# Moving the last output stores of a mixture-of-experts step from SyncE's queue to GpSimd's

## The edit

The five stores of the finished tiles leave SyncE's stream and stand at the end of GpSimd's stream, behind its ten gathers. They count on the semaphore `out_stored`, which GpSimd's four earlier stores of the recurrent state already brought to 64, and GpSimd waits for 64 + 80. The semaphore `y_final` is gone.

```diff
-        comb_s comb_v comb_rs fin_ready y_final act_chain dve_chain pool_chain""".split()
+        comb_s comb_v comb_rs fin_ready act_chain dve_chain pool_chain""".split()
...
     @block.sync
...
                 sp.wait_ge(S[done], used)
                 sp.dma_start(dst, src).then_inc(full, 16)
-        for t in range(NT):
-            sp.wait_ge(S["fin_ready"], t + 1)
-            dst = a["out_p"][0] if t == 0 else a["out_s"][0, (t - 1) * P:t * P, :]
-            sp.dma_start(dst, fin[t]).then_inc(S["y_final"], 16)
-        sp.wait_ge(S["y_final"], 16 * NT)
 
     @block.gpsimd
...
                 pool.indirect_dma_start(ypair[t][:, c, :], None, y_dram,
                                         bass.IndirectOffsetOnAxis(ap=slot_i[:, c, t:t + 1], axis=0))\
                     .then_inc(comb_gather[t], 16)
+        for t in range(NT):
+            pool.wait_ge(S["fin_ready"], t + 1)
+            dst = a["out_p"][0] if t == 0 else a["out_s"][0, (t - 1) * P:t * P, :]
+            pool.dma_start(dst, fin[t]).then_inc(S["out_stored"], 16)
+        pool.wait_ge(S["out_stored"], 64 + 16 * NT)
```

## The program it belongs to

```python
def hier_moe(x, p):
    ...
    gates = jnp.sum(jax.nn.one_hot(expert_ids, N_EXPERTS, dtype=jnp.float32) * w_sel[..., None], axis=1)
    hg = jnp.einsum('td,edf->tef', xt, p['w_gate'])
    hu = jnp.einsum('td,edf->tef', xt, p['w_up'])
    act = jax.nn.silu(hg) * hu * gates[:, :, None].astype(x.dtype)
    return jnp.einsum('tef,efd->td', act, p['w_down']).reshape(bsz, seq_len, d)

def trunk_layer(x, cvec, p, state, grid):
    ...
    h = rms_norm(x, p['g_norm'][2]) * (1.0 + sc2) + sh2
    x = x + g2 * rms_norm(hier_moe(h, p), p['g_norm'][3])
    return x, new_state
```

## Baseline

| | |
|---|---|
| time, median of 3 runs | 910.66 us (910.39 to 911.3) |
| profiled execution: its own time, its span | 910.66 us, 908.8 us |
| TensorE busy | 832.4 us (92%) |
| VectorE busy | 409.5 us (45%) |
| ScalarE busy | 269.2 us (30%) |
| GpSimd busy | 105.5 us (12%) |
| q1 (SyncE and weights), share of 16 DMA engines | 42.8%, 155.12 MB |
| q0 (GpSimd, software_dynamic), share | 9.3%, 28.99 MB |

### One profiled run, no edit

The page is one execution under the profiler, slowest core; times in us unless marked ns, Lnnn a source line. Parts: engine busy times, 40 slices in busy tenths (PEclk is TensorE's granted clock), DMA queues, the critical chain, the costliest instruction groups (busy, mean ns, idle before and its releaser), DMA issues.

```text
span 908.8 us, 17241 instructions
## 1 busy us (share of the span) xinstructions
PE 832.4 (92%) x6857; PEld 451.0 (50%) x6857; DVE 409.5 (45%) x799; ACT 269.2 (30%) x541; POOL 105.5 (12%) x205
## 2 busy tenths in 40 slices
PE   5898999999999999999998999789999999999930
PEld 1242555555355357555564455445555555555510
DVE  5645722122392392465345575643333333333327
ACT  1676311120200100326232233213333333333315
POOL 4000000000001000000001000022222222222231
PEclk9999999999999999999899999699999999999975
DMA  8958302240704402132006511999999999997145
GB/s 260 413 235 324 128 1 102 84 185 1 277 1 152 128 3 93 24 109 103 22 1 235 204 47 50 398 357 420 415 418 421 415 418 421 416 420 313 47 126 238
DMA packets 40201, 191.40 MB, mean 211 GB/s; under 512 B 4416, under 2 KB 4712, under 8 KB 32529
## 3 DMA queue, kind: packets, MB, share of 16 engines
q1 hardware_dynamic: 29146, 155.12, 42.8%
q0 software_dynamic: 8448, 28.99, 9.3%
q10 hardware_dynamic: 2552, 6.50, 2.0%
HBM read 174.14 MB, written 16.44 MB: 210 GB/s over the span
## 4 chain that ended last, share of the span: by engine, by line
PE 83%; DVE 7%; ACT 4%; issue 3%; DMA 2%; POOL 0%; SPq 0%; POOLq 0%; DVEq 0%; ACTq 0%
PE banks L1919 18%; PE banks L1584 15%; PE banks L1930 8%; PE banks L1720 4%; PE banks L1585 4%; PE banks L1824 4%; PE banks L1814 4%; PE banks L1546 3%; PE banks L1625 3%; PE banks L1729 3%; PE banks L1478 2%; PE banks L1525 2%; PE banks L1677 2%; PE banks L1658 2%; ACT arena L755 1%
## 5 line engine op out<-in xcount | busy, mean ns | idle before, releaser
L1919 PE MATMUL banks<-arena 128*32 128x256 f32 x3072 | 175.7, 380 | 1.5 <-DVE arena L1400 1.5
L1584 PE MATMUL banks<-arena 128*128 128x512 f32 x320 | 164.2, 595 | 2.6 <-ACT arena L708 1.6
L1919 PEld LDWEIGHTS banks<-arena 128*32 128x32 f32 x3072 | 95.7, 110 | 64.9 <-issue 2.3
L1585 PEld LDWEIGHTS banks<-arena 128*128 128x128 f32 x320 | 60.8, 190 | 76.5 <-issue 76.5
L1400 DVE STREAM_TRANSPOSE arena<-arena 128x256 f32<-128x256 f32 x49 | 32.2, 658 | 137.4 <-PE banks L1919 134.5
L1930 PE MATMUL banks<-arena 128*32 128x256 f32 x1536 | 91.7, 379 | 1.0 <-DVE arena L1424 1.0
L1930 PEld LDWEIGHTS banks<-arena 128*32 128x32 f32 x1536 | 50.0, 110 | 33.8 <-DVE arena L1424 1.2
L1585 PE MATMUL banks<-arena 128*128 128x128 f32 x320 | 61.5, 274 | 0.0
L1407 DVE COPY arena<-banks 32x256 f32<-32x256 f32 x98 | 41.4, 422 | 40.5 <-PE banks L1930 39.8
L849 ACT ACTIVATE arena<-banks 32x256 f32<-32x256 f32 x98 | 36.7, 374 | 71.5 <-PE banks L1930 70.9
L1584 PEld LDWEIGHTS banks<-arena 128*128 128x128 f32 x320 | 48.5, 192 | 6.1 <-issue 4.9
(11 more groups left out here) (378 smaller groups left out, 1027.7 us busy)
## 6 DMA issues: line engine op xcount, KB each, us to landing
arena<-in_w_gate SPq DMA_DIRECT2D x16, 2048.0 KB, 21.1
arena<-in_w_up SPq DMA_DIRECT2D x16, 2048.0 KB, 26.2
arena<-in_w_down SPq DMA_DIRECT2D x16, 2048.0 KB, 25.6
arena<-in_w_ada SPq DMA_DIRECT2D x12, 2048.0 KB, 13.7
arena<-in_w_in SPq DMA_DIRECT2D x7, 2048.0 KB, 7.8
expert_output<-arena ACTq DMA_DIRECT2D x49, 128.0 KB, 6.3
expert_output<-arena POOLq DMA_DIRECT2D x1, 4096.0 KB, 20.8
arena<-in_w_out SPq DMA_DIRECT2D x2, 2048.0 KB, 7.8
```

Source lines behind the costliest of these rows:

```text
L1584: M(ps[:, b, :], lhs, hT[:, k, CTX:TOK], start=k == 0, stop=k == KD - 1)
L1585: mm = M(ps[:, b + 1, 0:CTX], lhs, hT[:, k, 0:CTX], start=k == 0, stop=k == KD - 1)
L1919: mm = M(ps[q * LANE:(q + 1) * LANE, 2, 0:2 * P].rearrange("p (g f) -> p g f", g=2), xg[:, k, :], gate_up[e % 3][:, :, k, q * P:(q + 1) * ...
```

## On the chip

Slower: a run takes 0.82% more time than it did.

The changed kernel took 919.42 us (median of 6 runs, 917.35 to 920.73) against 911.08 us before (6 runs, 910.39 to 914.31). The ratio is 1.0082, 95% interval 1.006 to 1.0103: 0.8% slower, some 7.5 us. The medians are 8.3 us apart; the ratio counts all runs, and two of the six before took some 3 us longer than the other four.

What follows compares the result with a forecast made beforehand. VectorE's chain to the last scaled add (905.76 us) was taken to set the end, with one store behind it; 0.26 us later start plus 0.3 us later landing made +0.56 us, forecast 911.2 us, range 910.4 to 912.5 us.

Steps and rivals of the forecast that it cites:

- VectorE sets the end, and only the last store lies behind it: Behind the last expert: VectorE's chain ends at 905.76 us, then only the fifth store, span ending about 3.0 us later.
- The last store costs 0.56 us more on GpSimd: At the kernel's end: GpSimd's last store starts about 0.26 us later and lands 0.3 us later, +0.56 us.
- the 0.26 us of later start: At the last store: GpSimd was to start it about 0.26 us later after its scaled add than SyncE.
- GpSimd is free before the first tile: Behind the gathers: GpSimd's last gather ends at 889.80 us, before the first output tile at 891.95 us.
- the other four stores are hidden: Behind the last expert: stores start some 4 us or less apart, hidden behind VectorE's work on either queue.
- SyncE only ends sooner: On SyncE, which loses the five output stores: it only ends sooner, and nothing earlier in the kernel is touched.
- The way to a slower kernel: At the output stores: slow preparation beside busy VectorE and queueing, about 913.1 us; slower by over 0.2% had chance 0.11.

## Review

### Why the prediction was wrong

The forecast was no measurable change, 911.2 us with a range to 912.5 us. The kernel took 919.42 us against 911.08 us, ratio 1.0082 (1.006 to 1.0103).

**The main cause.** GpSimd leaves the program's block through a drain that takes 7.2 us after 103 transfers of its own. Before, it was over at 897.7 us, beside VectorE's last tiles and 10.7 us before the last landing. The change made GpSimd wait for the last landing at 908.4 us, so the drain ran after everything else, until 915.7 us. With the drain left out of the changed kernel the time was 912.55 us, ratio 1.0013 (0.9995 to 1.0032). With one late wait on GpSimd added to the old kernel, and all stores left on SyncE, it was 918.65 us, ratio 1.0075 (1.005 to 1.01).

**VectorE sets the end, and only the last store lies behind it: the step that failed.** It was right for the arithmetic. But measured from the end of the last scaled add, the span ended 3.0 us later before the change and 10.7 us later after it. The prediction took those 3.0 us to be one store, which only changes its issuer, and asked what the new issuer would add to it. The exit of the engine that waits last, behind that store, had no term in the sum, which put it at nothing: it is 7 ns on SyncE and 7,173 ns on GpSimd. The row was there to be read before the change, a drain of 21.4 us on GpSimd's queue, which went on for 7.9 us after the last gather (889.80 to 897.7 us), where SyncE's took 7 ns. In the chain that ended last only its first piece shows, beside the first gather, and nothing of those 7.9 us, since they had 10.7 us of slack (start us, us, what):

```profile
876.30 1.16 POOLq L98
```

**The last store costs 0.56 us more on GpSimd: right.** The start came 0.30 us after its add and the landing 2.9 us after the issue began, as forecast. In the kernel without the drain 3.5 us lay between the last add and the end of the span, 0.5 us more than before, in one trace each. One term was read a little wrong: SyncE's store starts 0.04 us after its add (891.95 to 891.99 us), not 0.02 us, and the 0.26 us of later start that the sum used is 0.30 - 0.04, so the sum stands. The Trainium skill (Perfetto Trace Analysis, DMA Instruction — SWDGE (GPSIMD)) says that the profile ends such an instruction when its descriptors are written, not when the data has moved; the trace agrees, with 0.53 us of issue against 2.9 us to the landing.

**GpSimd is free before the first tile, the other four stores are hidden: right.** Its last gather was issued by 887.95 us and the first tile was ready at 891.34 us. With the stores of the first two tiles on GpSimd and the last three on SyncE the kernel took 911.25 us, ratio 0.9997 (0.9982 to 1.0012), and with all five on GpSimd but no drain 912.55 us.

**SyncE only ends sooner: true, but nothing was gained by it.** SyncE reached its drain at 813.5 us instead of 908.6 us, where it had had only 7 ns to do (at 813.5 us, 123 ns). The two engines changed places as the last to leave, and with it 7 ns at the end became 7,173 ns.

**The way to a slower kernel was the wrong one.** It was said to be a slow preparation of stores beside a busy VectorE, at 913.1 us. No store was slow: the first took 0.58 us, the others 0.53 to 0.54 us. The chance of 0.11 given to a slower kernel was for a cause that did not occur. (Of the nine gathers before the 1.80 us one that it was drawn from, eight took 0.94 or 0.95 us and one 1.20 us; after the change the last gather took 0.94 us.)

How long the exit takes went with the number of GpSimd's transfers in every trace: 41 ns in a kernel that leaves out the computation and whose GpSimd issued no transfer, 135 ns in the same kernel after one, 6.85 to 7.17 us in the full kernel after 98 to 103, about 69 ns each. Between one transfer and 98 nothing was measured, and the full kernel differs from the empty one in more than its transfers. When SyncE waited for the stores in place of GpSimd, the drain no longer stood behind the landing: it ended 7.2 us after the last issue and 4.8 us after the last landing, and the ratio was 1.0056 (1.0038 to 1.0073). So it is work that can run beside a landing. What that work is no row shows. Nor were transfers told apart from the packets in them: 720 more packets came with the five more stores. And before the change the drain ended 7.9 us after the last gather was issued (889.80 to 897.7 us), about 1 us more than the same 98 transfers took when they had all landed; that rest is open.

### What to carry to other kernels

Before an engine is made the last to finish, read what its exit costs in the rows of the closing sequence. Here that was 7 ns on SyncE and 7.2 us on GpSimd, about 69 ns for each of the 103 transfers that GpSimd had issued in the whole kernel, and before the change only a slack of 10.7 us kept it unseen. Leave final stores and final waits to a queue with a cheap exit, and let GpSimd finish its stream at least its drain ahead of the end; and when a span ends later than its last landing, look behind the last instruction before blaming the queue.

### What was not expected of the hardware

- GpSimd's drain took 6.85 us when it had issued nothing for 18.8 us, after 98 transfers all of which had landed. Its length goes with their number (41 ns after none, 135 ns after one, 7,173 ns after 103).
- Before the change the other engines' drains took 7 ns (SyncE), 8 ns (ScalarE), 17 ns (VectorE) and 1,535 ns (TensorE, from 871.4 us on, with its last matmuls still running until 872.83 us). The Trainium skill (VectorE: DVE Perf Modes, The DRAIN you can't avoid) puts the drains of the runtime's preamble and postamble at about 12 ns on all five engines; the drains here stand at the end of the program's own block; they are of that size on the first three, and 7,173 ns on GpSimd after the change.
